# Norms ahead of the transposes, another order of transfers, and Silu from the convolution's bank, in a decoder step on eight cores

## What was changed

**Stage A.** `h` is split into `hn` (square, root, scaling) and `ht` (transposes and the copy to `hT`). `hn(0)` and `hn(1)` come first, and `hn` stays two tiles ahead of `ht`. There are three buffers `hb` in place of two. The copy to `hT` is DVE's. ACT's three exponentials of constants come ahead of its first square. Pool zeroes its 4096 columns after tile 3, issues z's weights after tile 11, the caches after tile 15, and the convolution's weights after tile 16. SP issues the two cache copies behind the first four stores of z.

**Stage B.** ACT's step from the bank is Silu with the bias, written straight to `xbcs` (and `xbss` for the sample); DVE's three instructions per pair, the buffer `thc`, and the semaphores between the two fall away. The convolution's weights and bias are no longer halved.

The diff, cut to its core:

```diff
-            hb = [A.bf(1024) for _ in range(2)]
+            hb = [A.bf(1024) for _ in range(3)]
-            def walk(h, qkv, blk, z, samp):
+            def walk(hn, ht, qkv, blk, z, samp):
+                hn(0)
+                hn(1)
                 for t in range(4):
-                    h(t)
+                    hn(t + 2)
+                    ht(t)
                 qkv(0)
                 for t in range(4, 8):
-                    h(t)
+                    hn(t + 2)
+                    ht(t)
                 qkv(1)
                 for i in range(4):
+                    hn(10 + i)
                     blk(i)
-                    h(8 + i)
+                    ht(8 + i)
                 qkv(2)
                 for i in range(4):
+                    if i < 3:
+                        hn(14 + i)
                     blk(4 + i)
-                    h(12 + i)
+                    ht(12 + i)
                     z(i)
-                h(16)
+                ht(16)
...
# SP: the copies to nks and nvs stand behind the first four stores of z
# ACT, stage A
-                    def square(t):
+                    def hn(t):
...
-                    def h(t):
-                        if t + 1 < NTL:
-                            square(t + 1)
-                        act.wait_ge(filled, "h", t)
-                        e.copy(out=hT[:, :, t * 128:t * 128 + rows], in_=pv[:, :, 0:rows]).then_inc(*hkept.up(t))
+                    def ht(t):
+                        pass
...
-                    square(0)
                     act.wait_ge(consts, "f")
# DVE, stage A
+                        if t >= 3:
+                            dve.wait_ge(filled, "h", t - 3)
+                        e.scalar_tensor_tensor(out=hb[t % 3][0:rows], ...
+                    def ht(t):
+                        dve.wait_ge(filled, "h", t)
+                        e.tensor_copy(out=hT[:, :, t * 128:t * 128 + rows],
+                                      in_=bbank("h", t)[:, :].rearrange("p (a b) -> p a b", a=8)[:, :, 0:rows]).then_inc(*hkept.up(t))
# Pool, stage A (roots are h)
                     for t in range(4):
                         h(t)
-                    pool.wait_ge(consts, "f")
+                    e.memset(vcpad[:, :, :, :], 0.0).then_inc(*padded.up("cache"))
+                    for t in range(4, 12):
+                        h(t)
                     e.dma_start(out=wz, ...)
-                    for t in range(4, 8):
+                    for t in range(12, 16):
                         h(t)
-                    e.memset(vcpad[:, :, :, :], 0.0).then_inc(*padded.up("cache"))
                     e.dma_start(out=ckb, ...)
...
+                    h(16)
                     e.dma_start(out=wx, ...)
-                    for t in range(8, 17):
-                        h(t)
# ACT, stage B
-                    def tanh(S, j):
-                        n = pn[S, j]
+                    def silu(S, j):
                         act.wait_ge(cmm, S, j)
-                        if n >= 2:
-                            act.wait_ge(xbc, *PR[n - 2])
-                        if n == 5:
-                            act.wait_ge(sxbc, 1)
+                        if S >= 2:
+                            act.wait_ge(yoff_mm, 2 * S - 3, 1)
                         for b in range(2):
-                            i = e.activation(out=thc[n % 2][:, b * 256:(b + 1) * 256], in_=bank("Q", S, j)[:, b * 256:(b + 1) * 256], func=AF.Tanh, ...
-                        i.then_inc(*cth.up(S, j))
+                            blk = 2 * j + b
+                            i = e.activation(out=xbcs[S % 2][:, blk, :], in_=bank("Q", S, j)[:, b * 256:(b + 1) * 256], func=AF.Silu,
+                                             bias=cbh[:, blk:blk + 1])
+                        i.then_inc(*xbc.up(S, j))
# DVE, stage B
-                    def conv_out(S, j):
-                        dve.wait_ge(cth, S, j)
-                        e.tensor_scalar(out=thc[sl], in0=thc[sl], scalar1=1.0, scalar2=None, op0=ALU.add).then_inc(*cth1.up(S, j))
...
-                            i = e.scalar_tensor_tensor(out=xbcs[S % 2][:, blk, :], in0=bank("Q", S, j)[:, b * 256:(b + 1) * 256], ...
-                        i.then_inc(*xbc.up(S, j))
```

84 lines of the change are left out of this document (23 added, 61 removed).

## The program it belongs to

```
def _rmsnorm(x, w):
    y = xf * lax.rsqrt(jnp.mean(xf * xf, axis=-1, keepdims=True) + EPS)
    return (y * w.astype(jnp.float32)).astype(x.dtype)

def _causal_conv(xbc, prev, w, bias):
    xp = jnp.concatenate([prev, xbc], axis=1)
    y = xp[:, 0:L] * w[0]
    for i in range(1, CONV_W):
        y = y + xp[:, i:i + L] * w[i]
    return jax.nn.silu(y + bias), xp[:, -(CONV_W - 1):]

def _block(x, ...):
    h = _rmsnorm(x, norm1)
    q, k, v, z, xbc, dt_raw, g_a, g_b = _split(h @ w_in)
    a_out = ... sliding-window attention of q, k, v with sinks ...
    m_out = ... xbc through _causal_conv, then the chunked state space; times silu(z) ...
    merged = sigmoid(g_a) * (a_out @ w_oa) + sigmoid(g_b) * (m_out @ w_ob)
    x = x + merged @ w_o
    return x + square(relu(_rmsnorm(x, norm2) @ w_up)) @ w_down
```

## The kernel as it stood

| | us |
|---|---|
| median of 3 runs | 1441.53 (1439.6 to 1443.47) |
| profiled execution, its own time | 1438.21 |
| span of its slowest core (3) | 1436.7 |
| spans of the 8 cores | 1429.5 to 1436.7 |
| TensorE busy | 1241.8 (86%) |
| DVE busy | 688.9 (48%) |
| ACT busy | 486.5 (34%) |
| Pool busy | 442.6 (31%) |

### Its profile

The page is one execution under the profiler, slowest core; times in us unless marked ns, Lnnn a source line. Parts: engine busy times, 40 slices in busy tenths (PEclk is TensorE's granted clock), DMA queues, the critical chain, the costliest instruction groups (busy, mean ns, idle before and its releaser), DMA issues.

```text
span 1436.7 us, 24739 instructions; the slowest of 8 cores (1429.5 to 1436.7 us)
## 1 busy us (share of the span) xinstructions
PE 1241.8 (86%) x8044; PEld 675.2 (47%) x8044; DVE 688.9 (48%) x1102; ACT 486.5 (34%) x935; POOL 442.6 (31%) x605
## 2 busy tenths in 40 slices
PE   1747699877888888777999999999999999999995
PEld 0323364665666666543444444444444444444442
DVE  1243356365877787883222223634334343443456
ACT  3244236354555445532222222531121111111143
POOL 4310640112343244422223222132332323323242
PEclk9868789998999899877999999999999999999997
DMA  9893001200212222543544005440312303213023
GB/s 192 137 159 74 21 22 60 72 16 24 76 46 68 75 59 55 102 103 58 82 52 52 15 31 114 140 92 1 59 14 46 59 1 59 31 30 59 2 103 140
DMA packets 97618, 93.42 MB, mean 65 GB/s; under 512 B 22163, under 2 KB 78867, under 8 KB 97462
## 3 DMA queue, kind: packets, MB, share of 16 engines
q0 software_dynamic: 47952, 34.11, 18.0%
q1 hardware_dynamic: 49542, 57.73, 13.5%
HBM read 103.33 MB, written 24.43 MB: 89 GB/s over the span
## 4 chain that ended last, share of the span: by engine, by line
PE 48%; DMA 1%; issue 1%; DVE 1%; ACT 1%; POOL 0%; DVEq 0%; POOLq 0%; ACTq 0%; SPq 0%
PE bank L1980 16%; PE bank L1999 15%; PE bank L1921 4%; PE bank L1936 4%; PE bank L1931 4%; PE bank L1962 3%; PE bank L1926 2%; DMA arena<-xin 1%; DVE arena L2137 1%; ACT arena L2075 0%; PE bank L1949 0%; ACT arena L2047 0%; DVE arena L2100 0%; DVE arena L2110 0%; POOL arena L1887 0%
## 5 line engine op out<-in xcount | busy, mean ns | idle before, releaser
L2137 DVE TENSOR_TENSOR arena<-arena,bank 128x512 f32<-128x512 f32 (+1 forms) x272 | 185.6, 687 | 275.4 <-PE bank L1999 273.6
L1980 PE MATMUL bank<-arena 128*128 128x512 bf16 (+1 forms) x1280 | 237.2, 342 | 9.8 <-ACT arena L2047 9.7
L1999 PE MATMUL bank<-arena 128*128 128x512 bf16 (+1 forms) x1088 | 243.5, 381 | 0.5 <-DVE arena L2137 0.5
L2166 POOL TENSOR_TENSOR arena<-arena 128x512 bf16<-128x512 bf16 (+1 forms) x160 | 141.6, 889 | 281.3 <-ACT arena L2047 281.2
L2047 ACT ACTIVATE arena<-bank 128x512 bf16<-128x512 f32 (+1 forms) x160 | 83.2, 522 | 353.0 <-PE bank L1980 347.2
L1980 PEld LDWEIGHTS bank<-arena 128*128 128x128 bf16 x1280 | 108.8, 98 | 134.7 <-issue 14.5
L1999 PEld LDWEIGHTS bank<-arena 128*128 128x128 bf16 (+1 forms) x1088 | 107.0, 99 | 129.0 <-issue 6.8
L1208 PE MATMUL bank<-arena 128*128 128x256 bf16 x768 | 97.7, 284 | 4.2 <-PEq L401 4.2
L1208 PEld LDWEIGHTS bank<-arena 128*128 128x128 bf16 x768 | 78.3, 102 | 24.8 <-issue 9.7
L2173 POOL TENSOR_TENSOR arena<-arena 128x512 bf16<-128x512 f32 (+1 forms) x40 | 42.7, 1075 | 147.7 <-DVE arena L2090 109.4
L453 PE MATMUL bank<-arena 128*128 128x128 bf16 (+1 forms) x136 | 15.6, 287 | 69.1 <-DVE arena L671 69.1
(11 more groups left out here) (227 smaller groups left out, 1936.2 us busy)
## 6 DMA issues: line engine op xcount, KB each, us to landing
arena<-xin SPq DMA_DIRECT2D x32, 512.0 KB, 5.1
arena<-sssm SPq DMA_DIRECT2D x16, 512.0 KB, 5.5
nss<-arena SPq DMA_DIRECT2D x16, 512.0 KB, 4.1
arena<-w_up POOLq DMA_DIRECT2D x8, 1024.0 KB, 11.2
arena<-w_down POOLq DMA_DIRECT2D x8, 1024.0 KB, 15.3
yout<-arena SPq DMA_DIRECT2D x16, 512.0 KB, 2.6
gzd<-arena SPq DMA_DIRECT2D x16, 256.0 KB, 2.0
arena<-arena SPq DMA_DIRECT2D x256, 0.8 KB
```

What stands on the lines that cost most here:

```text
L1980: i = e.matmul(banks[6 + f % 2][:, 0:n], lhsT=wup[p % 2][:, kc, f * 128:(f + 1) * 128], rhs=hT[:, kc, c0:c0 + n], start=(kc == 0), stop=(k ...
L1999: i = e.matmul(banks[2 + m % 4][0:rows, :], lhsT=upT[k % 2][:, f, j0:j0 + rows], rhs=wdn[p % 2][:, f, half * 512:(half + 1) * 512], start= ...
L2137: e.tensor_tensor(out=x1[0:rows, t, hs], in0=x1[0:rows, t, hs], in1=banks[2 + m % 4][0:rows, :], op=ALU.add).then_inc(*x1_add.up(p, t, half))
L2166: e.tensor_tensor(out=upT[k % 2][:, f, 0:n], in0=rl[f % 2][:, 0:n], in1=rl[f % 2][:, 0:n], op=ALU.mult).then_inc(*up_set.up(k, f))
```

## Forecast, written ahead of the run

Stages A and B were taken as chains of short waits with no engine full, TensorE as the chain late on. Stage A -39.9, stage B's chunks -14.3 and run-up -1 made -55 from 1441.5: 1386 us, range 1362 to 1414.

## Timing with the edit

Change in run time: -3.7%.

| | before | after |
|---|---|---|
| median, us | 1442.50 (4 runs, 1439.60 to 1443.56) | 1387.32 (4 runs, 1386.54 to 1391.67) |
| ratio, 95% interval | | 0.9627 (0.9602 to 0.9652) |
| span of the profiled execution's slowest core, us | 1436.7 | 1390.1 |
| stage B's first matmul, us of the span | 264.61 | 226.88 |
| first matmul behind stage B, us of the span | 671.32 | 624.33 |

The account below looks back on a forecast made before the run.

Parts of the forecast that it names:

- tiles 4 to 7: Stage A, from the end of the first projection to the second: 12.0 us become 8.8, -3.2 (-2 to -6).
- first loop: Stage A, four turns without z: 28.0 us become 18.3 with DVE slowest, -9.7 (0 to -11).
- second loop: Stage A, four turns with z and a last tile: 53.9 us become 28.2, 6.9 a turn, -25.7 (-17 to -29).
- third projection: Stage A, 32 matmuls: 9.92 us become 7.2 once dense, -2.7 (0 to -2.7).
- transfers, and all behind that projection: Stage A: z's weights land in time, convolution weights and cache copies cost nothing; 0, with +8 as the end for z.
- Rival 1: Stage A: scaling and copy share DVE's queue, each scaling waits 1.7 us, turns of 8.6; 1405 us, chance 0.14.
- The norm is the wait: Stage A: TensorE waits for the norm before transposes; some 13 us a turn with z, 5.3 without a norm.
- rivals 2 and 3: Stage B table switches: each costs 2.6 us, 1420 us, chance 0.09; or each costs 4 us, 1456 us, chance 0.04.
- rival 4: Stage B: Silu needs no table load, about 3 us gained a chunk; 1361 us, chance 0.08.
- the 36 us: Stage B: upper limit of added time if each of 26 table loads also cost a 1.38 us drain.
- what is late next: Stage B: after the change the late step is ACT, from the exponentials to the cast of pair 2.
- in today's clock: Stage B: one chunk walked through at the clock before the change, gaining 0.7 to 1.5 us, 1.1 taken.

Follow-up runs that it names:

- three edits: Changed kernel with DVE's scaled output early (1371.2 us); with Tanh in place of Silu (1359.2 us); with scaled output and Pool's copy both early (1358.1 us).
- A fourth: Changed kernel plus a one-column exponential ahead of each chunk's first raw copy on ACT, loading the table early: 0.9499, 1366.6 us.

## Looking back

### Why the prediction was right, and where it was not

**Stage A, -39.9 forecast.** By the traces -37.7, alone on the chip -39. Term by term, from TensorE's timelines of the two:

| term | forecast | measured |
|---|---|---|
| start | +1.4 | +0.2 (37.29 for 37.10) |
| tiles 4 to 7 | -3.2 | -2.7 (9.3 for 12.0) |
| first loop | -9.7 | -10.7 (17.3 for 28.0) |
| second loop | -25.7 | -29.4 (24.5 for 53.9) |
| third projection | -2.7 | -2.8 (7.08 for 9.92) |
| transfers, and all behind that projection | 0 | +8.1 (92.6 for 84.5) |

The loops gained more than forecast: the walk gave every turn of the second one 6.9, of which 1.0 was for a late square, and only one turn took that. The 0 for transfers was wrong: the convolution's weights and the cache copies are now in flight while TensorE is in its densest part (the DMA engines' busy share was 1.00 from 140 to 147 us), and with the old order the stall is gone and 7 us with it. The prediction looked only for a wait by semaphore on z's weights, which did not come; it named +8 as the end for that, and its bounds for the stage leave it out. What TensorE waits for in that stall is, by the packets, a block of its own instructions, 1.0 to 1.5 us ahead of the stall's end in all eight cores. The Trainium skill, "Runtime: NRT & Kernel Launch", section "Instruction fetch mechanics", has an engine's instructions come by DMA in blocks, mostly hidden; the packets agree, and here one was not hidden. Which of the transfers held it up no run shows, since the run on their order moved all of them back. Rival 1 (DVE holds stage A) is out: turns are 5.2 to 6.9 and not 8.6. Of the sign that TensorE's 69.1 us at the transposes fall under 15, the first tile's wait was not set apart: 26.0 are left, 20.1 of them that one (17.9 in before). Of the edit's parts it is the scaling's distance that counts, as the prediction had it ("The norm is the wait"); that the copy's move to DVE is a small loss, it did not see.

**Stage B, -15.3 forecast.** Alone some -13, by the spans of the two profiles -9.3, by the medians of their eight cores -18.9. The chunk came out at 19.47 on the mean (forecast 19.4), but by another sum. What was right: two loads a chunk, 1.28 each, with the next activation 1.30 behind and no drain; two of them cost 1.46 and not 2 x 2.6, so rivals 2 and 3 are out; rival 4 (no load) is out by the 29 loads; DVE's wait for the activation is gone and the scaled output starts (399.68 - 390.17) = 9.5 us behind the point at which the exponentials could start, forecast 446.1 - 434.91 = 11.2. The Trainium skill, "ScalarE: Activation LUTs", section "What ACT_TABLE_LOAD costs", adds 1.38 us of drain to each load; in these packed queues no row shows it, and the 36 us did not come.

The step that failed is "what is late next". The prediction had TensorE end the chunk on DVE's scaled output or its own work, with ACT next. It waited for Pool, which the prediction did not walk through at all. With DVE earlier, the decayed x fell beside Pool's first long step and stretched it from 0.93 to 1.90 us; the scaled output fell beside both long steps, was stretched from 2.21 to 3.97, and stretched the copy behind them from 0.18 to 0.65. TensorE waited 1.69 us for that copy. The sum took 3.56 us from the weights to the scaled output, and the scaled output's own length, from the earlier trace rows, where the weights had been stretched (2.51 for two, 1.29 apart from Pool) and the scaled output less (2.21, and 1.41 apart): durations that held only for who ran beside whom in before. The sum also put both loads on the path at full length, where the exponentials behind the first run 0.50 us shorter. Nor did "in today's clock" hold. The trace of before has a clock of 0.92 from 340 to 450 us, after 0.95, and a chunk at full clock against one that is not differs by 20.05 - 18.44 = 1.61 us, more than the 1.1 forecast for the whole change. The forecast chunk gain of 1.1 is therefore 1.44 on the mean, of which an unknown part is the clock; 13 x 1.44 = 18.7 is the 18.9 of the eight cores. On the profiled core the late state load, 12.53 us for 3.64, took part of it back. The prediction left that load out: it counted transfers in stage A alone.

So the mechanism of stage A was right, and the sum came out right by luck as well. Two things that it had not seen stood against each other, a loss of 8.1 late in stage A, and gains that were larger than forecast, 45.4 - 39.9 = 5.5 us in stage A up to the end of that projection and 13 x (1.44 - 1.1) = 4.4 in the chunks. For the two profiled cores, with +8.9 (12.53 - 3.64) at the state load, that is -55 + 8.1 + 8.9 - 5.5 - 4.4 = -48, where they show -46.6. By the medians of eight cores it is -37.0 for the -39.9, -18.9 for the -15.3, and +1.7 for the 0 behind them, -54 in all; the medians of the times show -55.

### What to carry to other kernels

A loop bound by a norm in front of its transposes was freed here by the distance between scaling and use, with squares and roots early enough to allow it; the copy's move was no part of it. Test the parts singly before keeping them all. When one engine's steps are moved, walk through every engine that will now run beside them: a duration read in the old trace holds only with its old neighbours. Moving a step earlier on an engine that is waited for can cost more than it gives, if it closes up work that another engine used the gaps of. Before a loss on the slowest core is put into a sum, look for it on the other seven.

### What the runs showed of the hardware

- DVE steps with two inputs in SBUF and Pool's steps on SBUF stood still for each other: two scaled outputs took 1.41 us alone, 3.97 beside two of Pool's long steps and 5.95 beside three in a row; Pool's own 0.93 became 1.90 beside the decayed x, which had begun 0.11 us earlier (398.54 and 398.65). DVE steps with an input in a PSUM bank (line 1677, 1.27 us for two) were not stretched beside Pool in the same chunks. The Trainium skill, "SBUF — State Buffer", section "SBUF: two separate sides", tells of a port pair that the two engines share, held by one for a whole instruction while the other is blocked, and names DVE steps with two SBUF inputs against a GpSimd step that reads SBUF; these rows agree, with the addition that the scaled output stood through several of Pool's steps in a row, and it would have spoken against taking DVE's times from the earlier trace rows.
- A table load set off by a one-column activation (0.21 us) in an idle stretch left the path, and in packed work two loads of 1.28 us cost 1.46 us of TensorE's time a chunk.
- The clock is worth as much as the waits: chunks of one and the same kernel took 18.44 or 20.05 us, and three edits that took 0.3 to 1.6 us off a chunk at full clock (18.15, 16.98 and 16.88 for 18.44) brought it to 1.00 from 340 to 450 us. A fourth that took 0.79 off (17.65) brought it to 0.97 only, so the length of a chunk alone does not decide it.
- TensorE's instructions came late once: beside transfers that kept the DMA engines busy (share 1.00), one of its 16 KB packets ended only 1.0 to 1.5 us before TensorE went on, in all eight cores, and TensorE stood 2.4 to 5.2 us with no semaphore to wait for. With the transfers in the old order that packet ended 5.3 to 7.5 us ahead.
